# Tiles of one attention branch placed in the attention's last steps, and two weight splits in halves at its middle steps

**Trace summary.** How to read it: one execution, slowest core, us unless ns; L and a number is a source line. 1 busy time by engine, 2 the same in 40 slices (tenths; PEclk the granted TensorE clock), 3 DMA queues, 4 the chain that set the end, 5 groups by cost and what they waited for, 6 DMA issues and landing times.

```text
span 1787.8 us, 26544 instructions
## 1 busy us (share of the span) xinstructions
PE 1731.4 (97%) x10006; PEld 1477.8 (83%) x10006; DVE 1223.5 (68%) x1866; ACT 1029.4 (58%) x1875; POOL 668.0 (37%) x656
## 2 busy tenths in 40 slices
PE   7999999999999999999999999999999999999998
PEld 5876888888867888888888887988888888778887
DVE  6876699967785699957665645766576647457663
ACT  4477566655566666646554656555465546555552
POOL 3124337611134256604660030665056600307640
PEclk9999999999999999999999999999999999999999
DMA  9633566575534566576656632766577566328662
GB/s 257 174 97 85 175 179 181 177 238 170 150 86 118 166 189 189 177 224 188 189 177 226 207 121 71 213 188 205 173 210 190 179 223 204 103 74 221 189 212 71
DMA packets 412226, 306.73 MB, mean 172 GB/s; under 512 B 10083, under 2 KB 366901, under 8 KB 412098
## 3 DMA queue, kind: packets, MB, share of 16 engines
q1 hardware_dynamic: 411314, 304.31, 58.2%
q0 software_dynamic: 784, 0.72, 0.3%
HBM read 303.94 MB, written 1.05 MB: 171 GB/s over the span
## 4 chain that ended last, share of the span: by engine, by line
PE 76%; DVE 17%; issue 3%; ACT 3%; DMA 1%; SPq 0%; DVEq 0%; ACTq 0%
PE bank L1374 25%; PE bank L1377 12%; PE bank L1458 8%; PE bank L1460 8%; PE bank L1459 8%; DVE wlo L848 6%; DVE CB L1170 6%; PE bank L1425 3%; PE bank L1436 3%; PE bank L1437 2%; DVE UB L856 2%; ACT whi L526 1%; PE bank L1658 1%; PE bank L1609 1%; DMA raw<-in_w_in 1%
## 5 line engine op out<-in xcount | busy, mean ns | idle before, releaser
L848 DVE TENSOR_TENSOR wlo<-raw,whi 128x1024 fp32r<-128x1024 f32 (+1 forms) x568 | 726.9, 1305 | 203.5 <-ACT whi L526 199.8
L1374 PE MATMUL bank<-hsA,whi 128*128 128x512 f32 x2480 | 797.1, 399 | 2.0 <-DVE TA L856 2.0
L526 ACT ACTIVATE whi<-raw 128x1024 fp32r<-128x1024 f32 (+1 forms) x568 | 571.4, 1033 | 139.3 <-PE bank L1460 96.9
L1377 PEld LDWEIGHTS bank<-hsA,wlo 128*128 128x128 f32 x2480 | 467.4, 188 | 106.3
L1377 PE MATMUL bank<-hsA,wlo 128*128 128x256 f32 x2480 | 495.6, 279 | 0.0
L1374 PEld LDWEIGHTS bank<-hsA,whi 128*128 128x128 f32 x2480 | 384.2, 189 | 5.1 <-DVE wlo L848 3.2
L526 ACT ACTIVATE low<-bank 128x256 f32<-128x256 f32 (+1 forms) x404 | 151.2, 379 | 343.7 <-PE bank L1374 307.2
L1250 POOL TENSOR_TENSOR HB<-CB,UB 128x256 f32<-128x256 f32 x88 | 123.9, 1408 | 353.8 <-ACT CB L529 353.2
L1458 PE MATMUL bank<-whi,hid 128*128 128x512 f32 x528 | 206.1, 390 | 2.0 <-DVE wlo L848 2.0
L1460 PE MATMUL bank<-wlo,hid 128*128 128x512 f32 x528 | 205.5, 389 | 0.0
L1459 PE MATMUL bank<-whi,hid 128*128 128x512 f32 x528 | 205.4, 389 | 0.0
(11 more groups left out here) (232 smaller groups left out, 1941.0 us busy)
## 6 DMA issues: line engine op xcount, KB each, us to landing
raw<-in_ffn_w_up SPq DMA_DIRECT2D x176, 512.0 KB, 5.2
raw<-in_ffn_w_down SPq DMA_DIRECT2D x120, 512.0 KB, 4.5
raw<-in_w_in SPq DMA_DIRECT2D x104, 512.0 KB, 5.7
raw<-in_ffn_w_gate SPq DMA_DIRECT2D x88, 512.0 KB, 4.0
raw<-in_w_out SPq DMA_DIRECT2D x32, 512.0 KB, 4.5
raw<-in_ffn_w_down SPq DMA_DIRECT2D x24, 256.0 KB, 2.9
G<-in_norm_g SPq DMA_DIRECT2D x12, 512.0 KB, 7.3
raw<-in_cmp_w SPq DMA_DIRECT2D x8, 512.0 KB, 5.1
```

The costliest lines, as they stand in the source:

```text
L526: return nc.scalar.activation(out_, in_, func, **kw)
L848: v.tensor_tensor(wlo[c_ % RING][:, x:y], raw[:, c_ % RAW, x:y], whi[c_ % RING][:, x:y].bitcast(F32), ALU.subtract)\
L1374: return mm(out_[:, 0:2 * n], whi[slot][:, at:at + P], rhs[:, 0:2 * n], start=x == 0, stop=False, **g32)
L1377: return mm(out_[:, n:2 * n], wlo[slot][:, at:at + P], rhs[:, 0:n], start=False, stop=False, **g32)
```

**Old kernel.**

| what | value |
|---|---|
| timed runs, median (lowest to highest) | 1790.0 us (1788.09 to 1793.23) |
| profiled execution, its own time | 1789.56 us |
| its span | 1787.8 us |
| busy: PE, DVE, ACT, POOL | 1731.4, 1223.5, 1029.4, 668.0 us |
| ACT, `whi` from `raw`, one half (L526) | mean 1033 ns, x568 |
| DVE, `wlo`, one half (L848) | mean 1305 ns, x568 |
| PE, value product (L1658), first and last start | 120.9 and 548.6 us |

**Computes.**

```python
o_a = swa_sink_attention(qa, ka, va, attn_sinks)              # (256, 512)
o_b = nsa_attention(qb_raw, qb_rot, kc, vc, ks, vs, kw, vw, gates)   # (256, 512)
mixed = sigmoid(g_a) * (o_a @ w_branch_a) + sigmoid(g_b) * (o_b @ w_branch_b)
x = x + rms_norm(mixed @ w_out, attn_post_gain)
```

**Modification.** The split of the chunk after next (`mix 1`) leaves step 19. It and the split of the chunk behind it (`gate 5`) are made in halves at the steps 7, 9, 11 and 13, on ScalarE behind that step's exponentials and on VectorE behind its reciprocal. Of `mix 0`, the two tiles that need branch A alone are made on TensorE behind the value products of the steps 21 and 22, in banks 4 and 5; the first waits for the last minimum and for branch A's outputs. The order of `mix 0`'s tiles is now (block 0, A), (block 1, A), (block 0, B), (block 1, B), and the copies, sums and GpSimd's waits follow it. The sigmoids of the early gates come behind the copies of the tiles.

```diff
+SPLIT_STEPS = (7, 9, 11, 13)
...
+        p["fill"] = p["mix_tile"][0]
...
+    PLACED.update({p["fill"] + m: 4 + m for p in PLAN.one for m in range(2)})
+    def mix_order(x):
+        return [(0, 0), (1, 0), (0, 1), (1, 1)] if x == 0 else [(0, 0), (0, 1), (1, 0), (1, 1)]
@@ ScalarE
                 m = i - SKEW - 2
+                if m == len(MAPS) - 1:
+                    low_copy(p["fill"])
...
-                if i == len(MAPS) + 1:
-                    split_to(p["early"][3][0] + 3)
+                if i in SPLIT_STEPS:
+                    s_ = SPLIT_STEPS.index(i)
+                    split_to(p["early"][3][0] + 3 + s_ // 2, s_ % 2)
...
-            act.wait_ge(tile_out, fourth + 2)
             for j in range(EARLY):
+                if j < 3:
+                    low_copy(p["fill"] + 1 + j)
+                if j == 0:
+                    act.wait_ge(tile_out, fourth + 2)
                 sigmoids(j)
...
-                for n in range(2 if kind == "gate" else 4):
+                for n in range(2 if kind == "gate" else 4 if n_ else 0):
                     low_copy(t + n)
@@ VectorE
-                if i == len(MAPS) + 1:
-                    split_to(p["early"][3][0] + 3)
...
+                if i in SPLIT_STEPS:
+                    x = SPLIT_STEPS.index(i)
+                    split_to(p["early"][3][0] + 3 + x // 2, x % 2)
                 m = i - SKEW - 2
+                if m == len(MAPS) - 1:
+                    tile_sum(p["fill"], TA[:, 0, :])
...
-                    for n in range(4):
-                        tile_sum(t + n, TA[:, n, :])
+                    for n, (m, b) in enumerate(mix_order(x)):
+                        if x or n:
+                            tile_sum(t + n, TA[:, 2 * m + b, :])
@@ GpSimd
-                pool.wait_ge(tile_out, p["mix_tile"][q] + 2 * m + 2)
+                pool.wait_ge(tile_out, p["mix_tile"][q] + mix_order(q).index((m, 1)) + 1)
@@ TensorE
+            def mixed_tile(c, t, m, b):
+                chunk_here(c)
+                tile(t, c, [((4 * b + k) * 256 + m * P, hsB[:, 4 * b + k, :]) for k in range(4)])
...
                     ins.then_inc(pv_done, 1)
+                m = i - len(MAPS) - SKEW + 1
+                if m >= 0:
+                    if m == 0:
+                        pe.wait_ge(nmax_ready, done + len(MAPS))
+                        pe.wait_ge(o_done, 12 * L + 6)
+                    mixed_tile(p["branch"][0][2], p["fill"] + m, m, 0)
...
-                    chunk_here(c)
-                    for m in range(2):
-                        for b in range(2):
-                            tile(t + 2 * m + b, c, [((4 * b + k) * 256 + m * P, hsB[:, 4 * b + k, :]) for k in range(4)])
+                    for n, (m, b) in enumerate(mix_order(x)):
+                        if x or b:
+                            mixed_tile(c, t + n, m, b)
```

**Outcome.** Slower: a run takes 0.56% more time than it did.

The changed kernel takes 1797.13 us (median of 13 runs, 1792.05 to 1804.41), the kernel before 1787.61 us in 13 runs (1783.1 to 1793.23): a ratio of 1.0056 with a 95% interval of 1.0042 to 1.007. It is slower by 9.5 us. The profiled execution took 1801.02 us, its span is 1799.1 us, 11.3 us over that of the kernel before. It is slower than the median: in the 13 runs the time goes with the mean granted clock, from 1792.05 us at 0.996 to 1804.41 us at 0.987, and the profiled one has 0.989 (0.994 in the profile of the kernel before).

What follows compares the result with a forecast made beforehand. VectorE and TensorE take turns through attention. Per layer, 4.85 us won against last transposes 5.6 us later gave +0.8 us, or +3 us with most clock gain lost; +6 us for two layers: 1796 us, range 1784 to 1804 us.

Steps and rivals of the forecast that it cites:

- The direction: Whole kernel: slower; chance of slower by over 0.3% 0.42, within 0.3% 0.33, faster by over 0.3% 0.25.
- What is won at the end: End of attention, per layer: two TensorE waits gone and first product tiles at full clock, together 4.85 us.
- the wait of 1.75 us: End of attention: TensorE's wait behind VectorE's split goes, as no split is left there; 1.75 us per layer.
- the wait of 0.70 us: End of attention: TensorE's second wait is hidden by the 1.4 us tile placed after the last product; 0.70 us.
- 2.4 us of half clock: First two tiles of the product behind attention: 2.4 us shorter per layer at full clock.
- the last transposes come about 5.6 us later: End of attention on TensorE: last transposes about 5.6 us later, from about 7 us on VectorE partly regained in the tail.
- VectorE's waits: Middle steps, for ScalarE's half: 1.6 us in the two steps with two heads, 0.5 us in two with four.
- VectorE's former pauses: Middle steps: 1.7 us of VectorE's earlier pauses absorb part of the halves' cost, leaving about 7 us.
- 1.4 us that TensorE was to make good in the tail: Attention's tail: TensorE takes back some of VectorE's about 7 us, so its last transposes come about 5.6 us later.
- 8.9 us of work and waits on VectorE: Middle steps, per layer: four halves of 1.18 us plus waits for ScalarE, 8.9 us before pauses are taken off.
- pauses of TensorE of 2 to 3 us in the middle: Middle of attention: TensorE pauses 2 to 3 us, losing most of the clock's gain; net +3 us per layer.
- strongest other outcome: Middle steps: short VectorE waits and slack leave 1.5 us on TensorE; 1784 us. Faster by over 0.3%: 0.25.

**Why the prediction was right, and which terms were off.**

**The main cause.** The changed kernel is slower by 9.5 us because VectorE's four halves of the weight splits, in the attention's middle steps, each wait for ScalarE's half of the same step, and TensorE waits behind VectorE and then runs at half clock. The attention up to its last transposes takes 54.5 and 53.7 us in the two layers instead of 44.0. With ScalarE's halves one step earlier, and VectorE's where they were, it took 47.1 and 46.2 us and the kernel 1784.94 us against 1785.92 us for the kernel before in the same session; with VectorE's halves one step later and behind the sum for the attention output, and ScalarE's where they were, 46.0 us and 1784.85 us. With the halves alone, and no tile placed, it took 54.6 and 53.1 us and the kernel 1799.74 us.

**The time.** Forecast were 1796 us and slower; it is 1797.13 us, a ratio of 1.0056 to before. That the two are only 1.1 us apart is luck: 1796 us was the 1790.0 us of three runs of the kernel before and 6 us of loss, while 13 runs of it have a median of 1787.61 us and the loss is 9.5 us. The loss was forecast 3.5 us too small, and the start 2.4 us too high. The direction is no luck. The mechanism was named: the half on VectorE can start only behind ScalarE's, which stands behind the exponentials of the same map.

**What is won at the end: the right size.** Forecast were 4.85 us per layer, from the wait of 1.75 us, the wait of 0.70 us and 2.4 us of half clock. Measured: from the last transposes to the first product of `gate 4` 12.32 us became 7.35 us, 5.0 us. Which part of the change brings it was told less well: the tile placed behind the last value product was said to be needed for the 0.70 us; with no tile placed the stretch took 7.78 us, so the tiles bring 0.4 us and the removed split 4.5 us.

**What the middle costs: forecast too small.** The step was that the last transposes come about 5.6 us later, and that half clock in the middle takes most of the 2.4 us back, 2.2 us: 7.8 us in all. They come 10.5 and 9.7 us later. Three terms were off. VectorE's waits were estimated at 1.6 us in the steps with two heads and 0.5 us in those with four, 4.2 us together; they were 2.51, 2.53 and twice 0.63 us, 6.3 us together, since ScalarE had itself waited for TensorE's transposes (1.21 us) and copied them before the exponentials and its half. The sum took off 1.7 us for VectorE's former pauses; in the changed kernel VectorE still paused 0.39, 1.32 and 0.70 us for TensorE's scores between the first and the last half. And it took off 1.4 us that TensorE was to make good in the tail, for which it gave no number of the trace. Forecast were 8.9 us of work and waits on VectorE and 5.6 us of them at the last transposes; measured were 11.2 us (four halves of about 1.23 us and 6.3 us of waits) and 10.5 us, with the half clock in it. The forecast let TensorE wait for VectorE's next minimum; what ended its pauses of 2.76 and 2.20 us was the sum for the attention output, which stands just ahead of that minimum on VectorE. With VectorE's half put behind that sum the stretch shrank to 50.0 and 51.0 us and the kernel to 1792.15 us, so its place is part of the cost and not the main part.

**The clock: right in place, too small in size.** Forecast were pauses of TensorE of 2 to 3 us in the middle, and behind them a loss of most of what the clock gives back at the end, 2.2 us per layer. The pauses were 2.76 and 2.20 us in the first layer and 2.76, 2.04 and 2.01 us in the second. The end kept the full clock, 1.00, in both layers; the half clock, 1.2 GHz, went to the middle, where the same matmuls were busy for 47.9 us instead of 41.9 us in the first layer and for 45.2 us in the second: 6.0 and 3.3 us more. The granted clock was 0.50 from 127 to 129 us and from 134 to 143 us, behind the two pauses. The Trainium skill, "TensorE: Matmul & The Clock Gate", section "HAM oscillation — how this bites in real kernels", tells of matmul bursts that start at the half clock again behind each wait for data. This case's trace agrees in kind behind those two pauses, but not behind each: behind the 2.01 us in the second layer (546.7 to 549 us) the granted clock stayed 1.00.

**Waits and clock trade against each other.** In the first layer the idle time of TensorE grew by 4.5 us (6.57 from 2.12) and its busy time by 6.0 us; in the second idle grew by 6.4 us and busy by 3.3 us. The sums are 10.5 and 9.7 us: the matmuls of the first layer were 2.7 us slower, and its stretch only 0.8 us longer. A likely reason, not shown by itself, is that VectorE's wait passes while TensorE is slow, so that the clock's loss is not simply added to the wait's.

**What was not foreseen.** The stretch from the first product of `gate 4` to the output product became 0.6 us longer, with the placed tiles only (without them 40.52 us, as before). And the placed tiles cost so little only beside the halves: with the tiles placed and the splits where they were, the kernel took 1795.57 us, and with VectorE's sums moved ahead of its split 1794.37 us. ScalarE reaches its weight splits some 5 us later there, behind the tile copies, a table load of 1.28 us and eight sigmoids. The Trainium skill, "ScalarE: Activation LUTs", section "What ACT_TABLE_LOAD costs", has about 1283 ns for the load; the trace agrees with 1.28 us. That this order is what costs there was not tried by itself.

**The way to a faster kernel.** The prediction's strongest other outcome was a kernel won by short waits of VectorE: 3.35 us less per layer, 1784 us. With the waits taken away by one step of distance the kernel took 1784.85 and 1784.94 us, but the agreement of the times is luck again, as the kernel before took 1785.94 and 1785.92 us beside them and not 1790. Against it both are within the spread (ratios 0.9992, interval 0.9974 to 1.0009, and 0.9985, interval 0.9965 to 1.0004), so no gain is shown in the time. The stretches of the traces add up to less: 2.3 us less per layer with VectorE's halves one step later, 1.3 and 2.2 us with ScalarE's one step earlier.

**What to carry to other kernels.**

When work that passes from one engine to the next is put into a step of a pipeline, put a step between the two engines' parts: in the same step the second engine waits for all that the first has in that step, here 6.3 us of waiting for 4.2 us of copying, and everything behind it in its own order waits too. Free time of an engine, summed over a stage, does not say that a piece fits; look at what stands behind it in the order, and whether the pipeline's next turn hangs on it. And before splitting the credit of a change between its parts, run each alone in both directions: here each part alone was slower than the kernel before (1799.74 and 1795.57 us against 1785.94 us), in another stretch each time.

**What the runs showed of the hardware that was not expected.**

In the kernel with ScalarE's halves one step earlier the same pause of TensorE, 2.01 us before the same value product in both layers, was followed by a granted clock of 0.50 in the first layer (126 to 128 us) and left it at 1.00 in the second (516 to 526 us); the attention up to its last transposes took 47.05 and 46.21 us. With VectorE's half behind the output sum a pause of 1.69 us before the same product was followed by 1.00 in the first layer (126 to 128 us) and by 0.58 in the second (520.8 to 523 us). And with the halves alone, in the second layer, TensorE ran behind a pause of 2.77 us at 0.90 on the mean for 1.8 us, and only then, without another pause, at 0.50 (532 to 534 us). In the kernel before, pauses of 0.92 and 0.93 us in the same stretch left the clock at 1.00 in both layers. So a pause of about 2 us may cost the clock or not in one and the same execution, and a trace of one layer isn't enough to tell its price. It shows in the whole time too: the 13 runs of the changed kernel go from 1792.05 us at a mean granted clock of 0.996 to 1804.41 us at 0.987.
